# Routing from the residual in two expert layers, and the first mixer's norm moved into its output product

## The diff under test

Expert layers: the norm stage ahead of them is gone. The router's weights are multiplied with the norm's scale, logits come straight from `X`, the part of the shift is added as a small vector, and 1/rms multiplies the logits of each token afterwards. `X` is turned by a matmul against a diagonal matrix of scales (made by GpSimd in the mixer before), ScalarE multiplies by 1/rms as it copies, and GpSimd adds the shift to the rows before they are stored. Counting takes 6 matmuls instead of 14 (4 instead of 5 in layer 1); the one-hot of rows is made in two halves; 28 matmuls without a use stand before the sum that reads it; four weight splits of layer 0 move behind the routing. In layer 1 unused overflow tiles are not stored, tile rows without a token get an index outside the table, and the last tile is stored by ScalarE's queue in two halves.

First mixer: the norm stage is gone; a new `even_out` does the output product's half of `H` first for four output chunks, with the squares, sums and scaling of `Z` beside it.

```diff
...
+    def make_turning(self, pool, layer, done):
+        nb = 2 - layer
+        for k in range(KD):
+            first = 0 if layer == 0 else SEQ
+            out = self.H[:, k, first:first + nb * P].rearrange("p (c n) -> p c n", c=nb)
+            self.nc.gpsimd.tensor_tensor(out, self.c("ident").unsqueeze(1).to_broadcast([P, nb, P]),
+                                         self.scale_mod[:, 1 + 2 * layer, k, 0:nb].unsqueeze(2).to_broadcast([P, nb, P]),
+                                         ALU.mult).then_inc(done, 1)
...
+    def even_out(self, Z):
...
+        order = [(n, 1) for n in range(4)] + [(n, 0) for n in range(4)] + [(n, part) for n in range(4, KD) for part in range(2)]
...
+                @block.gpsimd
+                def _(pool):
+                    pool.wait_ge(s["h_lo"], KD)
+                    self.make_turning(pool, 0, s["turning_made"])
...
+                    def totals():
+                        pe.wait_ge(s["summed"], KD - 1)
...
+                    def spread():
+                        pe.wait_ge(s["diag_made"], 1)
...
+                    for i, (n, part) in enumerate(order):
+                        pe.wait_ge(s["lo_done"], i + 1)
+                        first, last_one = i == min(j for j, o in enumerate(order) if o[0] == n), i == ends[n]
+                        if n >= 4 and first:
+                            pe.wait_ge(s["added"], 2 * (n - 3))
+                        for j in range(PK):
+                            k = PK * part + j
+                            if i == 0:
+                                pe.wait_ge(s["h_lo"], j + 1)
+                            if i == 4:
+                                pe.wait_ge(s["z_lo"], j + 1)
+                            w = slice(j * P, (j + 1) * P)
+                            last = self.product(ps[:, n % 4, :], wh[:, i % SLOTS, w], wl[:, i % SLOTS, w], xh[:, k, :], xl[:, k, :],
+                                                first and j == 0, last_one and j == PK - 1)
+                            if (i, j) == (2, 1):
+                                totals()
+                            if (i, j) == (2, 6):
+                                spread()
+                        last.then_inc(s["used"], 1)
...
+                    hi(0)
+                    for k in range(KD):
+                        nc.scalar.activation(xh[:, KD + k, :], H[:, k, :], ACT.Copy).then_inc(s["h_hi"], 1)
+                    hi(1)
+                    nc.scalar.activation(parts[:], Z[:, 0, :], ACT.Square).then_inc(s["squared"], 1)
+                    for k in range(1, KD):
+                        if k >= 5:
+                            act.wait_ge(s["summed"], k - 4)
+                        nc.scalar.activation(ps[:, 4 + k % 4, :], Z[:, k, :], ACT.Square).then_inc(s["squared"], 1)
+                        if k == 3:
+                            hi(2)
+                    hi(3)
+                    act.wait_ge(s["totals"], 1)
+                    nc.scalar.activation(rstd[:], ps[:, TOTALS, 0:2 * NT], ACT.Sqrt, bias=self.eps[:, 0:1],
+                                         scale=1.0 / D).then_inc(s["rooted"], 1)
+                    hi(4)
+                    for k in range(KD):
+                        act.wait_ge(s["scaled"], k + 1)
+                        nc.scalar.activation(xh[:, k, :], Z[:, k, :], ACT.Copy).then_inc(s["z_hi"], 1)
...
+                    def z_lo(k):
+                        dve.wait_ge(s["z_hi"], k + 1)
+                        V.tensor_tensor(xl[:, k, :], Z[:, k, :], xh[:, k, :].bitcast(F32), ALU.subtract).then_inc(s["z_lo"], 1)
+
+                    def add(m):
...
+                        for c, t in halves:
...
+                    def summed(k):
...
+                        summed(k)
+                    lo(2)
+                    for k in range(4, KD):
+                        summed(k)
+                    lo(3)
+                    dve.wait_ge(s["rooted"], 1)
+                    V.reciprocal(rstd[:], rstd[:]).then_inc(s["inverted"], 1)
+                    dve.wait_ge(s["inverted"], 1)
...
+                    V.tensor_tensor(diag[:], self.c("ident").unsqueeze(1).to_broadcast([P, NT, P]), one.to_broadcast([P, NT, P]),
+                                    ALU.mult).then_inc(s["diag_made"], 1)
+                    lo(4)
+                    dve.wait_ge(s["spread"], 1)
+                    scaled(0)
+                    for k in range(KD):
+                        if k + 1 < KD:
+                            scaled(k + 1)
+                        z_lo(k)
+                        if k == 4:
+                            lo(5)
+                    for i in range(4, NP):
...
-            z = lambda k, t: Z[:, k, t]
-            self.rms_norm(z, z, KD, TT, lambda k, c: self.v("ssd_g", k))
-            self.out_projection("ABAB", 16, lambda k: Z[:, k, :] if k < 8 else self.H[:, k - 8, :], 0, TT)
+            self.even_out(Z)
...
                 def _(pool):
+                    for t in range(nt):
+                        for half in range(2):
+                            rows = stage_rows[t][:, half * 512:(half + 1) * 512].rearrange("p (k n) -> p k n", k=4)
+                            pool.wait_ge(s["h_copied"], 2 * t + half + 1)
+                            nc.gpsimd.tensor_tensor(rows, rows, self.shift_row(layer, t // 2, 4 * half, 4 * half + 4),
+                                                    ALU.add).then_inc(s["rows_shifted"], 1)
...
-                    pe.wait_ge(s["w_in"], 48)
-                    pe.wait_ge(s["cleared"], 1)
-                    for k in range(KD):
-                        j = k % 4
-                        last = nc.tensor.matmul(ps[32 * j:32 * j + 16, RB, 0:tokens], rw[:, k, :], H[:, k, 0:tokens],
-                                                start=(k < 4), stop=(k >= 4))
-                    last.then_inc(s["logits"], 1)
+                    def logits(k0, k1):
+                        for k in range(k0, k1):
+                            j = k % 4
+                            for c in range(nb):
+                                last = nc.tensor.matmul(ps[32 * j:32 * j + 16, RB, c * SEQ:(c + 1) * SEQ], rws[:, k, c, :],
+                                                        X[:, k, c * SEQ:(c + 1) * SEQ], start=(k < 4 and c == 0), stop=(k >= 4 and c == nb - 1))
+                        return last
...
                     def turn_rows(t):
...
                         for k in range(KD):
-                            last = nc.tensor.transpose(ps[:, 2 * (t % 3) + k // 4, (k % 4) * P:(k % 4 + 1) * P],
-                                                       H[:, k, t * P:(t + 1) * P], self.c("ident"))
+                            last = nc.tensor.matmul(ps[:, ROWS[t][k // 4], (k % 4) * P:(k % 4 + 1) * P], X[:, k, t * P:(t + 1) * P],
+                                                    self.turning(layer, k, t // 2), start=True, stop=True)
                         last.then_inc(s["h_turned"], 1)
+                    for k in range(KD):
+                        j = k % 4
+                        pe.wait_ge(s["dve_squared" if k % 2 else "act_squared"], k // 2 + 1)
+                        nc.tensor.matmul(ps[32 * j:32 * j + 32, 0, 0:tokens], self.c("ones", 32), sq[:, j, :],
...
+                    last.then_inc(s["shift_raw"], 1)
+                    pe.wait_ge(s["rw_scaled"], 1)
+                    logits(0, 2)
+                    pe.wait_ge(s["sums_copied"], 1)
+                    for t in range(nt):
+                        last = nc.tensor.matmul(ps[:, 1, 2 * t:2 * t + 2], sparts[:, t * P:(t + 1) * P], self.c("ones", 2),
+                                                start=True, stop=True)
+                    last.then_inc(s["totals"], 1)
+                    logits(2, KD).then_inc(s["logits"], 1)
+                    pe.wait_ge(s["shift_copied"], 1)
+                    for c in range(nb):
+                        last = nc.tensor.matmul(ps[:, 4, 16 * c:16 * c + 16], cpart[:, c:c + 1].to_broadcast([P, P]),
+                                                self.c("pair_sum", 16), start=True, stop=True)
+                    last.then_inc(s["shift_turned"], 1)
                     turn_rows(0)
...
-                    for t in range(nt + 1):
-                        for u in range(min(t + 1, nt)):
-                            last = nc.tensor.matmul(ps[:, RB, 16 * t:16 * t + 16], self.c("ones" if u < t else "upper_x"),
-                                                    mask[:, u, :], start=(u == 0), stop=(u == min(t, nt - 1)))
-                    last.then_inc(s["counted"], 1)
-                    pe.wait_ge(s["rows_made"], 1)
+                    for u in range(nt):
+                        nc.tensor.matmul(ps[:, RB, 16 * (u + 1):16 * (nt + 1)], self.c("ones"),
+                                         mask[:, u:u + 1, :].to_broadcast([P, nt - u, 16]), start=(u == 0), stop=False)
```

(109 more changed lines are left out.)

274 lines of the change are left out of this document (239 added, 35 removed).

## The computation

```python
# end of the first mixer: z from the state-space part, h from the convolution part
z = rms_norm(z, ssd_norm_g)
x = x + gate * (concat(z, h) @ ab_w_out)          # 2048 -> 1024, 512 tokens
# expert layer (layer 0: 512 tokens, layer 1: 256 tokens)
n = rms_norm(x, norm_ffn_g) * (1 + scale[c]) + shift[c]
scores = sigmoid(n @ router_w)                    # 16 experts
# best two of four in each group, best group: two experts per token
x = x + gate * sum_over_two(share * expert(n))
```

## The kernel as it stood

| | |
|---|---|
| time, median of 3 runs | 2987.56 us (2985.0 to 2988.52) |
| the profiled execution | 2985.41 us, span 2983.3 us |
| busy share of the span | PE 91%, DVE 59%, ACT 44%, POOL 9% |
| granted TensorE clock, mean | 0.955 |
| first mixer's output product, 384 matmuls | first at 525.63 us, last additions at 613.47 us |
| 740 to 800 us (experts, layer 0) | PE busy 60.00 of 60, DMA 414 GB/s, DMA share 1.03 |
| 1600 to 1640 us (experts, layer 1) | PE busy 39.91 of 40, DMA 409 GB/s, DMA share 1.03 |
| 1740 to 1787 us (end of layer 1's experts) | PE busy 38.68 of 47, DMA 299 GB/s |

### Its profile

The page is one execution under the profiler, slowest core; times in us unless marked ns, Lnnn a source line. Parts: engine busy times, 40 slices in busy tenths (PEclk is TensorE's granted clock), DMA queues, the critical chain, the costliest instruction groups (busy, mean ns, idle before and its releaser), DMA issues. The chain is left out here.

```text
span 2983.3 us, 38461 instructions
## 1 busy us (share of the span) xinstructions
PE 2710.9 (91%) x14667; PEld 2106.2 (71%) x14667; DVE 1758.4 (59%) x2733; ACT 1318.6 (44%) x2065; POOL 254.0 (9%) x234
## 2 busy tenths in 40 slices
PE   6999888969999979998799988999899899888998
PEld 4666566857888857888643337878678788877786
DVE  3799878448999966455510006546555545557554
ACT  3323264337888854342210005435454444446443
POOL 1000036001111010024000000002100000110000
PEclk8999989989999989999899999999999999989999
DMA  6556500229997132330579985543145454420542
GB/s 274 213 211 218 205 1 1 91 106 350 414 414 284 53 141 71 113 114 1 191 295 410 412 325 182 179 140 135 57 162 203 149 190 171 159 102 12 193 178 78
DMA packets 94501, 536.90 MB, mean 180 GB/s; under 512 B 10864, under 2 KB 12272, under 8 KB 70640
## 3 DMA queue, kind: packets, MB, share of 16 engines
q1 hardware_dynamic: 87408, 509.45, 45.7%
q0 software_dynamic: 6768, 24.64, 2.3%
q10 hardware_dynamic: 144, 0.35, 0.0%
HBM read 599.94 MB, written 22.54 MB: 209 GB/s over the span
## 5 line engine op out<-in xcount | busy, mean ns | idle before, releaser
L1274 PE MATMUL ps<-w_hi,x_hi 128*128 128x512 f32 x1136 | 451.2, 397 | 7.5 <-DVE x_lo L2984 3.9
L1276 PE MATMUL ps<-w_hi,x_lo 128*128 128x512 f32 x1136 | 444.7, 391 | 0.0
L1275 PE MATMUL ps<-w_lo,x_hi 128*128 128x512 f32 x1136 | 444.1, 391 | 0.0
L1274 PEld LDWEIGHTS ps<-w_hi,x_hi 128*128 128x128 f32 x1136 | 214.8, 189 | 51.6 <-DVE w_lo L2966 4.5
L1276 PEld LDWEIGHTS ps<-w_hi,x_lo 128*128 128x128 f32 x1136 | 214.4, 189 | 46.1
L1275 PEld LDWEIGHTS ps<-w_lo,x_hi 128*128 128x128 f32 x1136 | 214.9, 189 | 42.9
L1274 PE MATMUL ps<-w_hi,hidden_hi 128*128 128x512 f32 x536 | 210.8, 393 | 7.8 <-DVE hidden_lo L2971 6.0
L1274 PE MATMUL ps<-x_hi,w_hi 128*128 128x512 f32 (+1 forms) x512 | 202.1, 395 | 9.8 <-DVE w_lo L847 9.0
L1276 PE MATMUL ps<-w_hi,hidden_lo 128*128 128x512 f32 x536 | 209.1, 390 | 0.0
L1275 PE MATMUL ps<-w_lo,hidden_hi 128*128 128x512 f32 x536 | 208.8, 389 | 0.0
L1275 PE MATMUL ps<-x_lo,w_hi 128*128 128x512 f32 (+1 forms) x512 | 195.4, 382 | 0.0
(11 more groups left out here) (718 smaller groups left out, 5888.2 us busy)
## 6 DMA issues: line engine op xcount, KB each, us to landing
weights_A<-in_moe_gate SPq DMA_DIRECT2D x132, 512.0 KB
weights_B<-in_moe_up SPq DMA_DIRECT2D x132, 512.0 KB
weights_A<-in_ffn_gu SPq DMA_DIRECT2D x24, 2048.0 KB, 8.1
weights_B<-in_ffn_gu SPq DMA_DIRECT2D x20, 2048.0 KB, 8.1
weights_C<-in_moe_down SPq DMA_DIRECT2D x66, 512.0 KB
weights_D<-in_moe_down SPq DMA_DIRECT2D x66, 512.0 KB
weights_C<-in_ffn_down SPq DMA_DIRECT2D x24, 1024.0 KB, 7.1
second_weights<-in_moe_gate SPq DMA_DIRECT2D x44, 512.0 KB
```

The costliest lines, as they stand in the source:

```text
L1274: nc.tensor.matmul(out, w_hi, x_hi, start=first, stop=False)
L1275: nc.tensor.matmul(out, w_hi, x_lo, start=False, stop=False)
L1276: return nc.tensor.matmul(out, w_lo, x_hi, start=False, stop=last)
```

## Forecast, written ahead of the run

TensorE was taken to wait on serial norm and routing chains in three places, so what leaves a chain leaves the total. Gains of 12 (mixer), 16 (layer 0) and 12 us (layer 1), less about 1, gave 39 less: 2949 us, range 2940 to 2962.

## On the chip

The kernel now needs 0.9% less time.

The kernel now takes 2962.76 us (median of 4 runs, 2956.81 to 2964.59), against 2988.04 us before (4 runs on the same chip, 2985.0 to 2989.12). The ratio is 0.991, with a 95% interval of 0.9898 to 0.9922: 25.3 us less.

The account below looks back on a forecast made before the run.

Parts of the forecast that it names:

- no wait, but close: Layer 0: GpSimd's eight additions take 11.5 us and end about 2 us ahead of the first gather.
- The mixer's norm in its output product: First mixer: the product's first matmul starts 17 us earlier, 5 us are given back, gain 12 us.
- The rival: Layer 0's experts: DMA paces them, the earlier start buys nothing, mixer's gain is lost too; 2995 us; chance of slower 0.02.
- Layer 0's scores: Expert layer 0: from the norm's squares to the scores 25.7 us become about 13, gain 13 us.
- Counting and the rows' tokens: Expert layer 0: counting with 6 matmuls instead of 14 gains 2.5 us, the halved one-hot 0.5.
- Turning: Expert layers: turning rows with real matmuls takes twice the passes, costing about 1 us on the chain.
- Layer 1's scores: Expert layer 1: from the norm's squares to the scores 19.1 us become about 10.
- Layer 1's fewer rows: Expert layer 1: the shorter end with fewer stores and gathers gains 2 us.

## Afterwards

### Why the prediction was right in its direction and 14 us off in its size

Predicted were 2949 us (2940 to 2962) and a faster kernel. It is faster, by 25.3 us where 39 were forecast. The median, 2962.76 us, lies 0.8 us above the range; by the ratio, 0.991 of the 2987.56 us that the prediction started from, it would be 2960.7 and just inside.

**The main cause: GpSimd's additions hold VectorE while it ranks.** The change lets GpSimd add the shift to the turned rows, eight additions of 128x512 in layer 0 and four in layer 1, beside VectorE's ranking of the experts. The prediction looked only at when they end, "no wait, but close". No gather waited for them; they ended 14.3 us ahead of the first one, where about 2 were forecast. The step that failed is that an addition off the chain costs the chain nothing. From the biased scores to the finished ranks the trace has 12.1 us where before it was 5.0 in layer 0, and 7.5 against 4.0 in layer 1; a comparison of 256 elements takes 1.38 to 1.46 us instead of 0.42, as long as one addition, and a reduction with a single input between them 0.42 as ever. Eight operations of layer 0's chain, 2.4 us in all before, took 9.4. With the additions left out alone both chains went back to 5.0 and 4.0 us and the kernel took 2945.18 us, 17.6 less; 10.6 of that are the two chains, 1.5 a shorter counting, and most of the rest lies in stretches that the additions don't touch. With GpSimd filling the same rows with zeros in place of adding, two-input operations beside the fills took 0.42 to 0.43 us, and the kernel 2948.34: it is the pair of both reading SBUF (the engines' on-chip memory) that collides, not GpSimd's activity. (A fill took 0.56 us and an addition 1.25 to 1.45, so the fills lie beside fewer operations.)

The Trainium skill has the rule, on the page "SBUF — State Buffer", section "Who interferes with whom": a VectorE instruction with two SBUF inputs contends with a GpSimd instruction that reads SBUF, but not with one that only writes it, and the ports that they share are an exclusive lock, so that the later one is blocked. The traces here agree, with 0.42 us that became 1.38 to 1.46 beside the additions and stayed 0.42 beside the fills.

**The mixer's norm in its output product: the earlier start right, what is given back mis-sized.** Forecast were 12 us (17 from an earlier start, 5 given back). The first product came 17.5 us earlier after the stage's start, and the stretch to the last additions is 12.6 us shorter, so 4.9 were given back. That this meets the 5 is luck: in this execution the granted clock was 0.50 over the product's first 5 us, and the product took 93.6 us. In the six other kernels with this stage it was 0.99 to 1.00 there and the product took 91.2 us, against 88.7 before. So 2.5 us are given back, and the stage gains 14.7 to 15.1 us. With this part alone in the kernel before, the time fell by 13.9 us in the medians (11.3 by the ratio).

**The rival: refuted.** It said that the DMA engines pace layer 0's experts, so that an earlier start is lost. With the mixer's part alone the first gather of that layer came 16.4 us earlier and the last one 16.3; the tiles stay 17.7 us apart with TensorE busy in the whole of the steady stretch. In the changed kernel the lead is 19.6 us at the fourth gather and 19.8 at the last.

**Layer 0's scores: right. Counting and the rows' tokens: right in their sum, by luck.** The forecast of 13 us to the scores was met with 13.2. Counting and the rows' tokens gave 3.2 us (forecast 3.0), but counting gave 1.3 where 2.5 were forecast, and the stretch from there to the tokens 1.9 where 0.5 were: the 16 matmuls that read the one-hot took 1.86 us behind the 28 filler matmuls and 3.61 without them before, and no term of the sum had that.

**Turning: mis-sized.** About 1 us was forecast for turning by real matmuls. The first turning, which stands ahead of the sums that the scores wait for, grew from 1.09 to 2.03 us in layer 0 and from 1.97 to 3.57 in layer 1, 2.5 us together. With it put behind these sums, the way from the residual to the biased scores shortened by 1.5 us in layer 0 and, against kernels at about the same granted clock, by 2.6 to 2.9 in layer 1. (The kernel's total with that edit, 2956.49 us, has an interval that overlaps the changed one's; the stretches show it.)

**Ahead of layer 0's first gathered rows: a gap that no term had.** TensorE idles 2.9 us there, after which the clock stood at 0.82 in the first tile against 0.92 before, and 2.2 us were lost up to the fourth gather. In the two kernels with the old expert layers the gap was 0.2 and 0.3 us and the granted clock behind it 1.00; in the six with the new ones 2.9 to 6.3 us and 0.74 to 0.81. Twice the filler matmuls didn't close it, since the rows then landed 9.5 us after the gather's issue, 3.85 us after the filler's end; that the clock loss hangs on this idle gap is therefore argued and not shown.

**Layer 1's scores: sized for a clock that wasn't granted.** Forecast were 9 us, from 19.1 to about 10 between the squares and the scores; it took 13.1, and 5.9 were gained up to the biased scores. The granted clock was 0.64 over these 14.2 us from the stage's start, and the 16 turning matmuls took 3.57 us. In the kernel that moves every row again, whose router is the same, the granted clock was 0.84, these matmuls took 2.03 us, and from squares to scores it was 9.6 us, what was forecast. The router's data arrive 4.1 to 4.2 us after the first reader of the residual in both, so they don't make the difference. Why the clock differed no run shows.

**Layer 1's fewer rows: mis-sized the other way.** Forecast were 2 us for the end. The experts became 5.2 us shorter between the first gather and the last gathers. With all rows moved again this stretch was 292.3 us, 4.0 more than in the changed kernel and 5.5 to 5.8 more than in the four others that leave these rows out.

**What no term had.** 4.9 us were lost outside the changed stages (the end of layer 0, the second mixer, the last part of the program), 0.9 gained. Of the second mixer's 1.7 us, about 1.1 are the main cause once more: beside GpSimd's making of the diagonals for turning, 4.43 us from 1413.46, a weight split on VectorE took 1.47 us instead of 1.23 and the eight input splits behind it 3.58 instead of 2.77; with the first mixer's part alone, which makes no diagonals, they took 1.23 and 2.77. The end of layer 0 waits for a store's landing, 69.4 us after the last gather's issue is done here and 67.4 before; the six other kernels have 67.4 to 69.8, whatever the edit, so it is scatter.

In sum, against the trace's 23.2 us: mixer 12.6 (2.4 more without the low clock at its product's start), layer 0 to its fourth gather 6.2 (forecast 15), layer 1's router 4.4 (forecast 10), layer 1's experts 3.9 (forecast 2), the rest -4.0 (to the rounding of the parts).

### What to carry to other kernels

Work that is moved to GpSimd "for free" has to be checked against what VectorE does in the same microseconds: if both read SBUF, and VectorE's operations are small and serial, each of them can last as long as a whole GpSimd operation. So look at how long the other engine's operations last and not only at when the moved work ends; a fill with nothing to read did no such harm. And where work that ran ahead of a chain now runs inside it, price it at the clock that TensorE is granted there: layer 1's router took 10.7 us from the residual to the biased scores at 0.84 and 14.0 to 14.3 at 0.63 to 0.64, with no edit in it. So compare the granted clocks of a stretch before its length is put down to an edit.

### What the runs showed of the hardware that was not expected

- GpSimd's reading of SBUF stretched VectorE's operations with two SBUF inputs from 0.42 to 1.38 to 1.46 us (128x256) and from 0.22 to 0.94 to 1.22 us (128x64); a reduction with one input stayed at 0.42 and 0.22. An operation with one input and a scalar went from 0.19 to 0.68 us beside additions, and from 0.20 to 0.36 us beside fills.
- The first gather's rows were turned 4.6 and 4.7 us after its issue in the two kernels with the old expert layers, and 5.4 to 9.5 us in six with the new ones, which differ little from each other at that place. GpSimd's own issuing of the second gather took 0.99 us before and 1.76 us where VectorE splits weights, with two SBUF inputs, at the same time. In layer 0's steady tiles, before and after the change, an issue that begins 0.07 us behind the start of such a split takes 2.01 us; in each kernel the one tile whose issue begins ahead of the split (by 0.06 and 0.21 us) has 0.99. Beside a split with one input in PSUM (TensorE's output memory), at the third gather, it takes 0.98 to 0.99.
- A matmul that turns rows with a real diagonal took twice the recorded matmuls of one that turns them with the identity: 48 against 24 for three tiles of rows, 5.60 us against 2.82 for those that stand behind the pair sums.
- The same stage can run at another granted clock from one execution to the next, with no edit in it: the first 5 us of the first mixer's product at 0.50 in one kernel and at 0.99 to 1.00 in six, and layer 1's router at 0.63 to 0.64 in four and at 0.84 in one.
